# Late weight sums in halves of 256 columns and state decays in quarters of 256 on GpSimd

**Profiler page.** One profiled execution on the slowest core, in us unless ns is written; L12 is line 12 of the kernel. 1 busy time (PEld: TensorE's weight loads), 2 busy tenths in 40 slices (PEclk: granted clock), 3 DMA queues, 4 the chain that ended last, 5 costly groups with the idle time before them and its releaser, 6 DMA issues.

```text
span 567.5 us, 13134 instructions
## 1 busy us (share of the span) xinstructions
PE 528.8 (93%) x5276; PEld 409.9 (72%) x5276; DVE 291.0 (51%) x843; ACT 155.6 (27%) x415; POOL 166.1 (29%) x247
## 2 busy tenths in 40 slices
PE   7999999999999999999999999999999949699983
PEld 6899999977777787998899888657455425365442
DVE  3877667683645848456756344533524411405044
ACT  3258466414862012233100124210011101010114
POOL 6687678113051199644033222000000000000001
PEclk9999999999999999999999999999999969889999
DMA  9835454566982138694479898899999999999992
GB/s 264 238 102 155 147 162 150 180 208 230 319 226 79 11 99 264 195 304 131 154 236 366 335 423 314 345 424 419 421 419 420 419 422 422 419 419 422 422 364 86
DMA packets 81375, 158.03 MB, mean 278 GB/s; under 512 B 11182, under 2 KB 65083, under 8 KB 69251
## 3 DMA queue, kind: packets, MB, share of 16 engines
q1 hardware_dynamic: 76572, 153.56, 73.7%
q10 hardware_dynamic: 4743, 3.64, 2.5%
HBM read 149.40 MB, written 7.96 MB: 277 GB/s over the span
## 4 chain that ended last, share of the span: by engine, by line
PE 73%; DMA 11%; SPq 6%; DVE 4%; issue 4%; ACT 1%; ACTq 0%; DVEq 0%
PE ps L1552 14%; PE ps L1545 12%; DMA arena<-in_w_up_dram 8%; PE ps L1874 6%; PE ps L2265 5%; PE ps L2119 5%; PE ps L2071 5%; SPq L733 4%; PE ps L2175 3%; PE ps L1498 3%; PE ps L2326 3%; PE ps L2026 2%; DMA arena<-in_w_down_dram 2%; PE ps L2346 2%; PE ps L2172 1%
## 5 line engine op out<-in xcount | busy, mean ns | idle before, releaser
L1545 PE MATMUL ps<-arena 128*128 128x288 f32 x320 | 81.4, 409 | 0.7 <-DVE arena L2516 0.7
L1552 PE MATMUL ps<-arena 128*128 128x144 f32 x616 | 78.3, 287 | 0.0
L1552 PEld LDWEIGHTS ps<-arena 128*128 128x128 f32 x616 | 76.3, 190 | 2.4 <-issue 1.9
L2265 PE MATMUL ps<-arena 128*32 128x256 f32 x1024 | 63.1, 403 | 14.8 <-DMA arena<-in_w_up_dram 13.0
L1545 PEld LDWEIGHTS ps<-arena 128*128 128x128 f32 x320 | 59.7, 190 | 17.2 <-issue 1.7
L2265 PEld LDWEIGHTS ps<-arena 128*32 128x32 f32 x1024 | 36.6, 116 | 39.3 <-issue 23.0
L997 POOL TENSOR_TENSOR arena<-arena 128x512 f32<-128x512 f32 x2 | 2.5, 1274 | 204.4 <-ACT arena L1458 204.4
L2541 DVE SCALAR_TENSOR_TENSOR ps<-arena,ps 128x312 f32<-128x312 f32 x72 | 39.1, 545 | 2.2 <-ACT ps L1117 0.9
L1874 PE MATMUL ps<-arena 128*128 128x144 f32 x280 | 37.0, 290 | 0.3 <-issue 0.3
L1874 PEld LDWEIGHTS ps<-arena 128*128 128x128 f32 x280 | 34.9, 190 | 1.7 <-issue 1.4
L1498 PE MATMUL ps<-arena 128*128 128x128 f32 (+7 forms) x162 | 26.7, 284 | 7.2 <-DVE arena L3320 5.1
(11 more groups left out here) (453 smaller groups left out, 844.1 us busy)
## 6 DMA issues: line engine op xcount, KB each, us to landing
arena<-in_w_gate_dram SPq DMA_DIRECT2D x32, 1024.0 KB, 12.5
arena<-in_w_up_dram SPq DMA_DIRECT2D x32, 1024.0 KB, 17.7
arena<-in_w_down_dram SPq DMA_DIRECT2D x28, 1024.0 KB, 17.8
arena<-in_w_in_dram SPq DMA_DIRECT2D x26, 1024.0 KB, 5.7
out_dram<-arena SPq DMA_DIRECT2D x9, 512.0 KB, 5.3
arena<-in_w_branch_delta_dram SPq DMA_DIRECT2D x4, 1024.0 KB, 10.4
arena<-in_w_out_dram SPq DMA_DIRECT2D x4, 1024.0 KB, 5.4
arena<-in_state_delta_dram SPq DMA_DIRECT2D x7, 512.0 KB, 8.2
```

Of the source, the lines that this page charges most:

```text
L1545: last = mm(ps[n % 2][:, 0:T], w[:, k, P * (n % 2):P * (n % 2) + P], hT[:, k, :], start=(k == 0), stop=(k == KD - 1))
L1552: last = mm(to[:, 0:HT], left[:, k, :], right[:, k, :], start=(first and k == 0), stop=(k == HK - 1), skip_group_check=True)
L2265: last = mm(to[CAP * e:CAP * e + CAP, 0:FE], xgT[:, k, CAP * e:CAP * e + CAP], w[e][:, k, :], start=(k == 0), stop=(k == KD - 1))
```

**Timings so far.**

- time, median of 3 runs: 568.15 us (567.43 to 569.66)
- the profiled execution's own time: 569.31 us
- its span in the trace: 567.5 us
- TensorE (PE) busy: 528.8 us, 93%
- VectorE (DVE) busy: 291.0 us, 51%
- GpSimd (POOL) busy: 166.1 us, 29%
- ScalarE (ACT) busy: 155.6 us, 27%
- chain that ended last, by engine: PE 73%, DMA 11%, DVE 4%
- granted TensorE clock, mean: 0.983

**Reference program.**

```python
h = rmsnorm(x, norm1_w)
proj = jnp.einsum('btd,de->bte', h, w_in)          # the projection, 288 tokens in all
...
def step(S, xs):                                   # S: (batch, head, 128, 128)
    w_c, u_c, qd_c, aqk_c, kd_c, gl_c = xs
    v_new = u_c - jnp.einsum('bhcd,bhde->bhce', w_c, S)
    o_c = jnp.einsum('bhcd,bhde->bhce', qd_c, S) + jnp.einsum('bhij,bhje->bhie', aqk_c, v_new)
    S = S * jnp.exp(gl_c)[..., None, None] + jnp.einsum('bhcd,bhce->bhde', kd_c, v_new)
    return S, o_c
...
x = x + jnp.einsum('btd,de->bte', merged, w_out)
x = x + hier_moe(rmsnorm(x, norm2_w), ...)         # 32 experts
```

**Change tried.** Each of the four sums of a late pair becomes two instructions of 128 x 256, the first of which is waited for before the second is issued (`link` raises a semaphore with the instruction and waits for it on GpSimd). Each state's decay becomes four instructions of 128 x 256, the first three linked in the same way. The semaphores that other engines wait for are raised by the last part, as often as before. The sums of the early pairs and of the delta branch stay whole.

```diff
-                nc.gpsimd.tensor_tensor(s1, a21, a22, ALU.add).then_inc(S["pads"], 1)
+                def combine(to, a, b, op):
+                    if i in LATE_FAST:
+                        link(nc.gpsimd.tensor_tensor(to[:, 0:2], a[:, 0:2], b[:, 0:2], op))
+                        to, a, b = to[:, 2:HK], a[:, 2:HK], b[:, 2:HK]
+                    nc.gpsimd.tensor_tensor(to, a, b, op).then_inc(S["pads"], 1)
+
+                combine(s1, a21, a22, ALU.add)
                 pool.wait_ge(S["pads"], weights_summed(i, 1))
-                nc.gpsimd.tensor_tensor(s2, s1, a11, ALU.subtract).then_inc(S["pads"], 1)
-                nc.gpsimd.tensor_tensor(s3, a11, a21, ALU.subtract).then_inc(S["pads"], 1)
+                combine(s2, s1, a11, ALU.subtract)
+                combine(s3, a11, a21, ALU.subtract)
                 pool.wait_ge(S["pads"], weights_summed(i, 2))
                 if i in LATE_FAST[1:]:
                     pool.wait_ge(S["proj"], product(i - 1, L_P3))
-                nc.gpsimd.tensor_tensor(s4, a12, s2, ALU.subtract).then_inc(S["pads"], 1)
+                combine(s4, a12, s2, ALU.subtract)
...
                 for h in heads:
-                    nc.gpsimd.tensor_tensor(state[h], state[h], eGd[:, h, :].unsqueeze(2).to_broadcast([P, BD, P]),
-                                            ALU.mult).then_inc(S["sd_mul"], 1)
+                    for b0 in range(0, BD, BD // 4):
+                        own = slice(b0, b0 + BD // 4)
+                        ins = nc.gpsimd.tensor_tensor(state[h][:, own], state[h][:, own],
+                                                      eGd[:, h, own].unsqueeze(2).to_broadcast([P, BD // 4, P]), ALU.mult)
+                        if b0 + BD // 4 < BD:
+                            link(ins)
+                    ins.then_inc(S["sd_mul"], 1)
```

**After the run.** The kernel now needs 1.4% more time.

The changed kernel takes 576.17 us (574.60 to 577.98, 4 runs) against 568.22 us (567.43 to 569.66, 4 runs). The ratio is 1.0138 with a 95% interval of 1.0102 to 1.0174, so the change costs 5.8 to 9.9 us. The range of the prediction ended at 573.2 us.

What follows compares the result with a forecast made beforehand. TensorE, almost without a gap from 197 to 247 us, was taken to set the end; stalls of 1.5 and 0.2 us, or 3.5 us with a larger fixed part, gave a likeliest loss of 2.3 us: 570.5 us, range 567.9 to 573.2.

Steps and rivals of the forecast that it cites:

- The path: GpSimd's lateness reaches TensorE first at vx, needed by the third set of state products, with 2.2 us of slack.
- The cost of an added instruction: On GpSimd, an estimated 0.18 us for each added linked instruction: 0.54 us for a decay, 0.72 us for a pair.
- its alternative: If the fixed part of a two-input GpSimd operation is 0.15 us, the same sum gives 3.5 us.
- first stall: TensorE waits for vx ahead of its third set of state products: vx 3.7 us late, a stall of 1.5 us.
- The second stall: TensorE waits for the second sum of C, ready at 233.3 us and wanted at 233.1: 0.2 us more.
- It reaches the end: The likeliest loss, 2.3 us, reaches the kernel's end, since TensorE has no idle time afterwards to return it in.
- The way to the other side: VectorE operations waiting for a long GpSimd instruction get in between short ones, one of them on the path: 567 us.

**Why the prediction was wrong.**

**The main cause.** Splitting made GpSimd later and TensorE had to wait for it: the tile vx, the spread new values that the third set of state products reads, was done 6.2 us later by the trace, and TensorE stood idle for 4.27 us ahead of it. Behind the pause the granted clock was 0.50 (1.2 GHz) for some 8 us of work. Counted from the first small matmul of the stretch, which both kernels start at about 197 us, TensorE began the state products 3.51 us later than before and the next outer product 7.15 us later, so the lateness cost 3.5 us and the clock 3.6 us; the median rose by 8.0 us. With nothing split, but the same tile written three more times first, the kernel was as slow (577.7 us, pause 3.88 us, clock 0.50).

**The path was right.** The prediction named vx as the first hand-over to get tight and the slack there as 2.2 us. By the traces the tile came 5.66 us late, counted from the start of the stretch (6.23 less the 0.57 us by which that trace's stretch began later), and TensorE 3.51 us late: 2.15 us were in hand.

**The cost of an added instruction was too small.** The prediction took 0.18 us, 0.10 of it fixed, from two memsets, and 0.08 for the link. Measured from start to start an added linked instruction costs 0.26 us, in the sums (1.02 us over four) as in the decays (0.79 us over three). Both terms were short: with the links between the quarters taken out, a decay took 2.28 us where a whole one takes 1.86 and a linked one 2.64, which is 0.14 us for each added two-input operation and 0.12 us for each link. The 0.08 us is only the gap behind a linked instruction; an unlinked one is recorded as starting 0.04 us before the end of the one ahead of it. A decay became 0.79 us longer where 0.54 was forecast and a pair's sums 1.02 us where 0.72 was, which makes 5.66 us at vx in place of 3.7, and a stall of 3.5 us in place of 1.5. The prediction carried a fixed part of 0.15 us as its alternative; that one was right, and its sum (a first stall of 2.8 us) was still short by the link. The kernel without the links between the quarters took 571.2 us.

**The term that was missing is the clock.** The prediction let TensorE go on after the pause at full speed. With its first stall at the measured 3.5 us and nothing else, its sum would have given about 571.7 us, inside its range; the 3.6 us of the clock lead out of it. When the pause was filled with 28 matmuls that nothing uses, GpSimd being as late as ever, the clock stayed at 1.00 and the outer products started 2.9 and 2.7 us earlier than in the changed kernel; the span of the trace was 1.9 us and the median 1.5 us shorter (574.7 us, still beyond the range), so the clock's share of the total is less surely known than its 3.6 us in the stretch. The Trainium skill, "TensorE: Matmul & The Clock Gate", under "What's actually happening", says that the low clock is the default and that activity lifts it; the trace agrees, with 1.00 ahead of the pause, 0.50 behind it, and 0.96 in the stretch from 236 to 238 us after work had gone on.

**The second stall did not come.** The sum had 0.2 us more for the second weight sum of the projection pair C. With TensorE held up by 7 us that sum was in time; only with the clock kept up, by the 28 filler matmuls or by taking out the links, did a trace show the lateness of C's sums, 0.2 us in its products.

**"It reaches the end" held nearly.** Behind the stretch the changed kernel took 331.9 us against 332.8: the kernel before waits 0.91 us for an expert's weights near its end, the changed one no longer does. It isn't the size of the loss that decides this: the kernel with vx written three more times lost 7.87 us in the stretch, still waits 0.82 us there, and got nothing back.

**The way to the other side** was that VectorE operations held up by a long GpSimd instruction get in between short ones. That happened, off the path. The first line is the kernel before, the others the changed one:

```profile
197.06 2.69 DVE L2865 TENSOR_TENSOR arena<-arena 128x1024 f32<-128x1024 f32 x1
```

```profile
197.63 1.41 DVE L2876 TENSOR_TENSOR arena<-arena 128x1024 f32<-128x1024 f32 x1
200.97 0.30 DVE L2839 TENSOR_TENSOR arena<-arena,ps 128x144 f32<-128x144 f32 x1 [1.93 <-PE ps L1885]
```

The spreading of the first values over vx, a VectorE operation that starts while GpSimd decays a state, ends 1.3 us sooner, and VectorE then waits 1.93 us for TensorE, where it waited 0.65 us. It takes 2.69 or 2.70 us in all three traced kernels with whole decays and 1.41 us in all five with quartered ones. The Trainium skill, "SBUF — State Buffer", under "SBUF: two separate sides", calls the ports that VectorE and GpSimd share an exclusive lock held for a whole instruction, also for a VectorE operation with two inputs in SBUF, as this one has; both durations agree with it, and so do the two whole decays around the longer one, which took 4.74 us together where the next two took 3.76 us.

**What to carry to other kernels.**

An engine off the chain with 2 us in hand is one hand-over away from setting the end: add up what a split costs it (here 0.26 us for each added linked GpSimd instruction) up to each hand-over, with the fixed part taken from the same kind of operation and not from a memset, and from start to start and not from durations. Where the sum passes the slack, price the pause twice, once as idle time and once by the granted clock behind it; for TensorE the second was at least as large as the first in the three traces whose clock fell. Where the parts need no order between them, counting them on the consumer's semaphore in place of linking them saved about 0.12 us each.

**What the runs showed of the hardware.**

- Pauses of 0.98 and 1.45 us left the granted clock at 1.00; pauses of 2.52, 3.88 and 4.27 us were followed by 0.50. Of the kernel that had the 2.52 us pause, four executions of ten had the lower mean clock (0.975 or 0.976 against 0.980 to 0.983), and of the one with 1.45 us, one of seven (0.975), so the same kernel does not meet the low clock every time.
- The price of the low clock did not grow with the pause: 3.09, 4.07 and 3.64 us behind pauses of 2.52, 3.88 and 4.27 us.
- A GpSimd two-input operation of 128 x 512 took 1.27 us and each half 0.72 to 0.73 us; one of 128 x 1024 with a broadcast operand took 1.90 us and each quarter 0.61 us. From start to start an added instruction cost 0.14 us unlinked and 0.26 us linked; the durations alone would give 0.18 us.
- A VectorE two-input operation of 128 x 1024 that began while GpSimd decayed a state took 2.69 to 2.70 us beside whole decays (128 x 1024) and 1.41 us beside quarters.
